# Every fourth mask product on GpSimd, x blocks normalised ahead, store buffers for the last V tiles, gate tiles ended ahead of head changes

### What is the reference?

```python
def _branch_inputs(x, pos, norm_g, w_in, ln_g, ln_b):
    z = _rms_norm(x, norm_g) @ w_in
    q, k, v, ga, u, vc, gb = jnp.split(z, SPLITS, axis=-1)
    q = _rope(q.reshape(hs), pos)
    k = _rope(k.reshape(hs), pos)
    v = v.reshape(hs)
    u = jax.nn.gelu(u)
    vc = _layer_norm(jax.nn.gelu(vc), ln_g, ln_b)
    return q, k, v, ga, u, vc, gb
...
    for window, d in ((128, 1), (512, 4), (2048, 16)):
        s = jnp.einsum('brnqhk,brnshk->brnhqs', qb, kcat) * scale
        mask = (band[None] & has_prev)[None, None, :, None]
        p, lse = _softmax_lse(s, mask)
        o = jnp.einsum('brnhqs,brnshk->brnqhk', p, vcat)
        outs.append(o); lses.append(lse)
    return _combine(outs, lses)
...
    mixed = einsum('gts,bcsgk->bctgk', tril(w_s), chunks of vc) + b_s
    a = o_attn * silu(ga)
    c = u * mixed * silu(gb)
    y = _rms_norm(x + jnp.concatenate([a, c], axis=-1) @ w_out, final_g)
```

### What was edited?

The mask product of each unit with number 3 modulo 4 is done by GpSimd, with a semaphore of its own; the copies of the sampled queries move from ahead of the list to its first four units, and one memset moves to GpSimd. In `order_p` blocks 0 to 3 are normalised and transposed ahead of the first tile, and three weight loads are issued earlier. The last 8 V tiles get a bf16 buffer each. In `order_a` the number of gate chunks per unit is set so that no gate tile is open at 'XC', and the unit after it takes a whole tile.

```diff
@@ -79,6 +79,7 @@
 VSCR_OF = {k: i for i, k in enumerate(VSCR)}
+VRING = 40
 OWN = [k for k in KVT if TILES[k][1] >= 16]
@@ -119,14 +120,14 @@
         if p < 4:
-            while st['t'] <= (min(b + 1, 7) if k < FIRST_MID and p == 0 else b):
+            while st['t'] <= (3 if k < 3 else min(b + 1, 7) if k < FIRST_MID and p == 0 else b):
                 build(st['t'])
...
                 build(st['t'])
-        if k in (3, 8, 14):
-            ev.append(('W', (3, 8, 14).index(k) + 1))
+        if k in (1, 6, 12):
+            ev.append(('W', (1, 6, 12).index(k) + 1))
         ev.append(('N', k))
@@ -138,6 +139,8 @@
             ev.append(('PG', 0))
+        if k == LAST_OF_P[0]:
+            ev.append(('V1', 0))
         if k == LAST_OF_P[8] + 1:
@@ -179,11 +182,28 @@
 NQS = 16
+STRETCH = ((5, 22), (5, 20), (6, 20), (5, 20), (6, 20), (5, 20), (6, 20), (5, 18))
+
+
+def chunk_counts(scored):
+
+
+    out = []
+    for h, (tiles, n) in enumerate(STRETCH):
+        u0, c0 = len(out), out[-1] if out else 0
+        w = [0.0 if h and i == 0 else 1.0 + (0.7 if u0 + i in scored else 0.0) for i in range(n)]
+        if h:
+            w[1] = sum(w[2:]) * 16.0 / (16 * tiles - 16)
+        out += [c0 + int(round(16 * tiles * sum(w[:i + 1]) / sum(w))) for i in range(n)]
+    return out
+
+
 def order_a():
     chunks = [(g, j) for g in range(NFIRST, NG - 1) for j in range(16)]
-    scored = [4 + 9 * n for n in range(NQS)]
-    share = [1.0 + (0.7 if u in scored else 0.0) + (3.8 if u % 20 == 3 and u > 20 else 0.0) for u in range(160)]
+    scored = [6 + 9 * n for n in range(NQS)]
+    upto = chunk_counts(scored)
+    assert upto[159] == len(chunks)
     ev, gpos, late, made = [], 0, [], 0
@@ -199,7 +219,7 @@
             made += 1
-        n = int(round(len(chunks) * sum(share[:u + 1]) / sum(share)))
+        n = upto[u]
         while gpos < n:
@@ -220,6 +240,7 @@
         if h >= 1 and i == LAG - 1:
+            assert made == len(late) and gpos % 16 == 0
             ev.append(('XC', h - 1))
@@ -232,6 +253,8 @@
             ev.append(('WO', h - 1))
+        if u < 4:
+            ev.append(('QB', u))
         if gpos >= 16 * (GPIECE_LAST[5] + 1 - NFIRST) and ('WO', 9) not in ev:
@@ -250,6 +273,7 @@
 ORDERA = order_a()
+SP_AHEAD = {e[1]: sum(f[0] == 'SP' for f in ORDERA[:n]) for n, e in enumerate(ORDERA) if e[0] == 'QK'}
 SLOTS = [(e[0], e[1]) for e in ORDERA if e[0] in ('QK', 'SQ')]
@@ -340,6 +364,8 @@
         assert A.p <= r_mark
+        A.p = aq_mark + 1024
+        vbf += [A.bf(768).rearrange("p (h a c) -> p h a c", h=4, a=3) for _ in range(8)]
         A.p = r_mark
@@ -527,6 +556,10 @@
             return 16 if n < 4 else 16 * ((n - 4) // 2 + 2)
+
+        def vbuf(v):
+
+            return vbf[v % 2] if v < VRING else vbf[2 + v - VRING]
         def own_src(b):
@@ -649,6 +682,9 @@
             return a.rearrange("p (z r i) -> p z i r", z=2, r=8)
+
+        def on_pool(u):
+            return u % 4 == 3
         def unit_mask(u):
@@ -773,7 +809,10 @@
                         E.wait_ge(s_vin[2], 48 * (hp + 1))
-                    E.wait_ge(s_pt, u + 1)
+                    if on_pool(u):
+                        E.wait_ge(s_ptg, u // 4 + 1)
+                    else:
+                        E.wait_ge(s_pt, u - (u + 1) // 4 + 1)
                     for e in range(2):
@@ -796,7 +835,7 @@
                     E.wait_ge(s_kc[it % 2], 16 * (it // 2 + 1))
-                    E.wait_ge(s_qs, 11)
+                    E.wait_ge(s_qs, 10)
                     n = SLOT_OF['SQ', it]
@@ -900,9 +939,12 @@
                                 E.wait_ge(s_v1, 2)
-                            if v >= 2:
+                            if v == VRING:
+                                E.wait_ge(s_xn, 25)
+                                E.wait_ge(s_v1, 10)
+                            if 2 <= v < VRING:
                                 E.wait_ge(s_vs[v % 2], 16 * (v // 2))
-                            E.activation(out=vbf[v % 2][:, :, 0:3:2, :], in_=nbank(k).rearrange("p (h e c) -> p h e c", h=4, e=2), func=AF.Copy).then_inc(s_vbf, 1)
+                            E.activation(out=vbuf(v)[:, :, 0:3:2, :], in_=nbank(k).rearrange("p (h e c) -> p h e c", h=4, e=2), func=AF.Copy).then_inc(s_vbf, 1)
                             if k not in OWN_OF:
@@ -926,6 +968,8 @@
                             E.wait_ge(s_tr, 25)
+                        if pos == 1 and hh == 0:
+                            E.wait_ge(s_vx, 16 * (len(VSCR) - VRING))
                         if pos >= 2 and hh == 0:
@@ -1163,16 +1207,18 @@
                     gate_multiply(E, n - 2)
-            E.memset(KTsP.rearrange("p h t -> p (h t)"), 0.0).then_inc(s_qs, 1)
-            E.wait_ge(s_qs, 2)
-            for b in range(4):
-                E.tensor_copy(out=QsBD[0:64, b, :, 0:4], in_=QTA[0:64, :, 1024 + 4 * b:1028 + 4 * b]).then_inc(s_qs, 1)
-                E.tensor_copy(out=QsBD[64:128, b, :, 4:8], in_=QTA[64:128, :, 1024 + 4 * b:1028 + 4 * b]).then_inc(s_qs, 1)
-            E.tensor_copy(out=KTsP[:, :, 0:16], in_=KTs).then_inc(s_qs, 1)
             E.wait_ge(s_mkin, 16)
...
             for ev in ORDERA:
-                if ev[0] == 'QZ':
+                if ev[0] == 'QB':
+                    b = ev[1]
+                    if b == 0:
+                        E.wait_ge(s_qs, 1)
+                        E.wait_ge(s_qks, 1)
+                        E.tensor_copy(out=KTsP[:, :, 0:16], in_=KTs).then_inc(s_qs, 1)
+                    E.tensor_copy(out=QsBD[0:64, b, :, 0:4], in_=QTA[0:64, :, 1024 + 4 * b:1028 + 4 * b]).then_inc(s_qs, 1)
+                    E.tensor_copy(out=QsBD[64:128, b, :, 4:8], in_=QTA[64:128, :, 1024 + 4 * b:1028 + 4 * b]).then_inc(s_qs, 1)
+                elif ev[0] == 'QZ':
                     hp, n = ev[1], ev[2]
@@ -1189,7 +1235,7 @@
                     E.tensor_copy(out=by_token(num[0:64, :]), in_=by_number(XY[0:64, 0, :])).then_inc(s_yc, 1)
-                elif ev[0] == 'QK':
+                elif ev[0] == 'QK' and not on_pool(ev[1]):
                     u = ev[1]
@@ -1285,7 +1331,7 @@
                     if p == 1:
-                        E.wait_ge(s_xn, 5)
+                        E.wait_ge(s_xn, 4)
                     if p == 2:
@@ -1315,6 +1361,10 @@
                         E.tensor_tensor(out=of[o % 3][0:nt, :], in0=rt_[0:nt, :], in1=rtmp_[0:nt, :], op=ALU.add).then_inc(s_rof, 1)
+                elif ev[0] == 'V1':
+                    E.wait_ge(s_xn, 25)
+                    for q in range(2, 10):
+                        E.memset(vbf[q][:, :, 1, :], 1.0).then_inc(s_v1, 1)
                 elif ev[0] == 'PG':
@@ -1325,6 +1375,7 @@
                     elif ev[1] == 1:
+                        E.memset(KTsP.rearrange("p h t -> p (h t)"), 0.0).then_inc(s_qks, 1)
                         E.wait_ge(s_nat, LAST_OF_P[8] + 1)
@@ -1350,7 +1401,18 @@
             for ev in ORDERA:
-                if ev[0] == 'CK':
+                if ev[0] == 'QK' and on_pool(ev[1]):
+                    u = ev[1]
+                    if SP_AHEAD[u]:
+                        E.wait_ge(s_sout, 2 * SP_AHEAD[u])
+                    if u > 3:
+                        E.wait_ge(s_ptg, u // 4)
+                    if u == 3:
+                        E.wait_ge(s_mkin, 16)
+                        E.wait_ge(s_mtin, 16)
+                    E.wait_ge(s_exp, SLOT_OF['QK', u] + 1)
+                    E.tensor_tensor(out=PTf[u % (LAG + 1)], in0=PTf[u % (LAG + 1)], in1=unit_mask(u), op=ALU.mult).then_inc(s_ptg, 1)
+                elif ev[0] == 'CK':
                     E.wait_ge(s_qk, SLOT_OF['SQ', ev[1] - 2] + 1)
@@ -1361,6 +1423,7 @@
                     E.wait_ge(s_sos, it + 1)
+                    E.wait_ge(s_ptg, max([u // 4 + 1 for u in range(3, 160, 4) if SP_AHEAD[u] <= it]))
                     for e in range(2):
@@ -1419,11 +1482,12 @@
                         E.wait_ge(s_vbf, v + 1)
-                        E.dma_start(out=vscr[h4:h4 + 4, n * 128:n * 128 + 128, :].rearrange("h t c -> t h c"), in_=vbf[v % 2].rearrange("p h a c -> p h (a c)")).then_inc(s_vs[v % 2], 16)
+                        E.dma_start(out=vscr[h4:h4 + 4, n * 128:n * 128 + 128, :].rearrange("h t c -> t h c"), in_=vbuf(v).rearrange("p h a c -> p h (a c)")).then_inc(s_vs[v % 2] if v < VRING else s_vx, 16)
                 elif ev[0] == 'CI':
...
                     for q in range(2):
-                        E.wait_ge(s_vs[q], 16 * 24)
+                        E.wait_ge(s_vs[q], 16 * VRING // 2)
+                    E.wait_ge(s_vx, 16 * (len(VSCR) - VRING))
                     for q in range(3):
```

More of the change, by code:

```diff
@@ L453, in build_program @@
         s_vs = sems("vscr_landed", 2)
+        s_vx = sem("vscr_last_landed")
         s_vf = sem("vf_done")
@@ L475, in build_program @@
         s_qs = sem("qsbd_done")
+        s_qks = sem("ktsp_zeroed")
         s_vin = sems("v_in", 3)
@@ L490, in build_program @@
         s_pt = sem("pt_done")
+        s_ptg = sem("pt_gpsimd_done")
         s_pv = sem("pv_done")
```

### Where does the old version spend its time?

How to read it: one execution, slowest core, us unless ns; L and a number is a source line. 1 busy time by engine, 2 the same in 40 slices (tenths; PEclk the granted TensorE clock), 3 DMA queues, 4 the chain that set the end, 5 groups by cost and what they waited for, 6 DMA issues and landing times.

```text
span 1058.4 us, 18921 instructions; the slowest of 8 cores (1044.2 to 1058.4 us)
## 1 busy us (share of the span) xinstructions
PE 948.2 (90%) x6296; PEld 515.9 (49%) x6296; DVE 546.8 (52%) x865; ACT 422.1 (40%) x702; POOL 217.3 (21%) x211
## 2 busy tenths in 40 slices
PE   3569999899999998699879999888988987999997
PEld 2234444455555443244446544565655665644443
DVE  3466402455566574026751376776755765624334
ACT  3353222445545522245422223466555764712112
POOL 1123300121224374012220153022201211100000
PEclk9889999999999999999989999999988998999999
DMA  9485823345346319940089075489999996625332
GB/s 221 116 189 79 144 73 88 107 108 150 109 121 187 118 52 180 185 119 1 1 131 194 6 108 80 91 137 194 188 195 183 172 181 145 142 101 219 141 123 85
DMA packets 99551, 136.62 MB, mean 129 GB/s; under 512 B 38369, under 2 KB 81633, under 8 KB 94177
## 3 DMA queue, kind: packets, MB, share of 16 engines
q0 software_dynamic: 45184, 55.62, 34.9%
q1 hardware_dynamic: 51906, 75.52, 23.5%
q10 hardware_dynamic: 2368, 4.26, 1.1%
HBM read 164.40 MB, written 26.54 MB: 180 GB/s over the span
## 4 chain that ended last, share of the span: by engine, by line
PE 65%; DMA 15%; DVE 9%; ACT 5%; issue 4%; POOL 1%; DVEq 0%; ACTq 0%; SPq 0%; POOLq 0%
PE ps L714 35%; PE ps L852 12%; DMA arena<-vscr 6%; PE ps L712 5%; PE ps L792 5%; DMA vscr<-arena 3%; DMA arena<-w_in 3%; PE ps L779 2%; PE ps L760 2%; DMA arena<-cvt 2%; PE ps L681 2%; PE ps L724 1%; DVE arena L1101 1%; DMA arena<-x_halo 1%; DVE arena L1088 1%
## 5 line engine op out<-in xcount | busy, mean ns | idle before, releaser
L714 PE MATMUL ps<-arena 128*128 128x512 bf16 (+1 forms) x2144 | 485.8, 383 | 22.2 <-ACTq L920 13.1
L714 PEld LDWEIGHTS ps<-arena 128*128 128x128 bf16 (+1 forms) x2144 | 206.0, 98 | 266.8 <-issue 39.0
L1309 POOL TENSOR_TENSOR arena<-arena 128x512 f32<-128x512 f32 (+1 forms) x68 | 101.9, 1499 | 344.0 <-ACT arena L897 343.9
L792 PE MATMUL ps<-arena 128*128 128x344 bf16 (+1 forms) x704 | 138.5, 324 | 10.8 <-DVE arena L1025 10.5
L967 ACT ACTIVATE arena<-ps 128x512 bf16<-128x512 f32 x160 | 95.5, 598 | 86.7 <-PE ps L760 85.3
L852 PE MATMUL ps<-arena 128*128 128x512 bf16 (+1 forms) x576 | 124.6, 379 | 1.7 <-DVE arena L1191 1.7
L1087 DVE TENSOR_TENSOR arena<-arena 128x256 f32<-128x256 f32 (+1 forms) x68 | 68.4, 1007 | 105.5 <-ACT arena L897 103.1
L1195 DVE TENSOR_TENSOR arena<-arena 128x512 bf16<-128x512 bf16 x160 | 67.0, 423 | 60.5 <-ACT arena L967 58.8
L884 ACT ACTIVATE arena<-ps 128x512 bf16<-128x512 bf16 (+1 forms) x68 | 39.0, 574 | 147.7 <-PE ps L724 147.1
L792 PEld LDWEIGHTS ps<-arena 128*128 128x128 bf16 x704 | 68.6, 101 | 45.3 <-issue 14.9
L852 PEld LDWEIGHTS ps<-arena 128*128 128x128 bf16 (+1 forms) x576 | 55.8, 97 | 70.3 <-issue 2.4
(11 more groups left out here) (126 smaller groups left out, 852.7 us busy)
## 6 DMA issues: line engine op xcount, KB each, us to landing
arena<-w_in POOLq DMA_DIRECT2D x9, 2048.0 KB, 22.5
arena<-x_halo SPq DMA_DIRECT2D x16, 1024.0 KB, 8.3
arena<-x_own SPq DMA_DIRECT2D x16, 1024.0 KB, 5.9
vscr<-arena SPq DMA_DIRECT2D x48, 192.0 KB, 2.8
arena<-w_in POOLq DMA_DIRECT2D x8, 1024.0 KB, 18.5
arena<-ckt POOLq DMA_DIRECT2D x16, 512.0 KB, 14.4
arena<-cvt POOLq DMA_DIRECT2D x16, 512.0 KB, 10.8
y_own<-arena SPq DMA_DIRECT2D x8, 1024.0 KB, 4.1
```

What stands on the lines that cost most here:

```text
L714: ins = E.matmul(out=nbank(k)[0:nt, :], lhsT=xnT[:, j, t0:t0 + nt], rhs=W[:, j, :], start=(j == 0), stop=(j == 15))
L792: ins = E.matmul(out=gbank(g), lhsT=WG[w % 3][:, j, cs:cs + 128], rhs=xnT[:, j, t0:t0 + nt], start=(j == 0), stop=(j == 15))
L1309: E.tensor_tensor(out=rt_.rearrange("p (h f) -> p h f", h=8)[0:nt], in0=raw_.rearrange("p (h f) -> p h f", h=8)[0:nt], in1=C, op=ALU.mult) ...
```

### How fast was the old version?

| | before |
|---|---|
| three runs | 1071.11, 1072.54 and 1164.14 us, median 1072.54 |
| profiled execution | 1059.97 us |
| its span on the slowest core | 1058.4 us |
| spans of the 8 cores | 1044.2 to 1058.4 us |
| TensorE, VectorE, ScalarE, GpSimd busy | 90%, 52%, 40%, 20% |
| granted TensorE clock, 8 cores | 0.968 to 0.973 |
| chain that ended last | PE 65%, DMA 15%, DVE 9%, ACT 5% |

### Faster or slower?

Run time went down by 1.0%.

| | before | after |
|---|---|---|
| median | 1072.09 us (4 runs) | 1059.06 us (4 runs) |
| runs | 1071.11, 1072.54, 1164.14, 1071.63 | 1056.79, 1156.33, 1057.64, 1060.48 |
| ratio, 95% interval | | 0.990 (0.986 to 0.994) |
| profiled execution | 1059.97 us | 1056.79 us |
| VectorE, GpSimd busy | 546.8, 217.3 us | 548.3, 269.9 us |

The kernel became 1.0% faster, 13 us by the medians; the forecast was 26. The two runs above 1150 us are left out of the ratio; in the one of the kernel after, one die had a granted clock of 0.83 to 0.85.

A forecast was written before the change was run, and what follows sets the result against it. TensorE, busy 90% of the span, was taken as the bound, so only its idle stretches could be won back: 13 + 9 + 6 + 2 - 2 = 28 us, 1072.5 - 28 = about 1045; predicted 1046 us, range 1031 to 1062.

The forecast's parts named there:

- Start: First x blocks: of TensorE's 19.1 us of waits for normalised blocks, some 13 us go; competing weight loads keep the rest.
- V tail: Last V tiles: eight own store buffers remove TensorE's 13.1 us of waits behind V copies, counted as 9 us gained.
- Head changes: Gate matmuls at head changes: of 10.5 us waiting for VectorE's gate product, 6 us go with tiles ended beforehand.
- Query copies: Copies of the sampled queries, moved behind the first products: about 2 us gained, an estimate.
- GpSimd's products: Forty of 160 mask products on GpSimd slow VectorE's products beside them; counted as 2 us lost.
- The strongest way to the other side: VectorE, held 44 us by GpSimd, delays mask and gate products; TensorE waits 22 us, time about 1067 us.

### Why was the prediction right in direction and wrong in size?

The main cause of the gain is the earlier start: with x blocks 0 to 3 normalised and transposed ahead of the first tile, the first tile no longer waits 4.2 us for VectorE's copy of a transposed block, and the last x block is transposed 5.4 us earlier after the first matmul (353.4 to 348.0 us in the mean of 8 cores), 6.2 us earlier with that edit alone. The second part is the copies of the sampled queries, moved behind the first products: from the first scores to the first product with V 4.9 us instead of 7.3. These two parts alone gave 0.994 (0.988 to 1.000) of the time before, the whole change 0.990 (0.986 to 0.994). Nothing else in the change shortened its stage. The prediction added up 28 us, which is 1044.5 us, and was put down as 1046.

- **Start, forecast 13 us, measured 5 to 6.** The direction was right, but the step that failed is that 13 of the 19 us of waits for normalised x blocks would go. They stayed: 18.6 us before and 17.9 after up to the eighth block, in the mean of 8 cores. The part behind the first two tiles fell from 13.3 to 7.2 us, and the part ahead of them rose from 5.3 to 10.7, because the two moved transposes wait there instead, on an engine that works in order; the tiles ended 3.9 us later. What went is a wait that the prediction did not name, the first tile's 4.2 us for VectorE's copy, and 0.6 us for weights. I blamed the rest on weight loads that compete with x; with these loads issued late again the last x block was transposed at 346.9 us instead of 348.0, so that reason was wrong. That the chain of buffer, square and normalise behind each x block sets the pace was not tested.
- **V tail, forecast 9 us, measured none.** This step failed. The waits behind the V copies fell from 9.6 to 2.6 us in the mean of 8 cores, and those behind the gelu of vc rose from 7.1 to 15.3. The stage from the last transposed block to the last mixing product took 177.3 us with ten buffers, 176.4 before and 177.4 (on four cores) with the eight added buffers taken out of the changed kernel. Layer norm cannot begin until the last store has landed. That store was issued 10.7 us earlier (73.2 instead of 83.9 us after the last transposed block) and had landed 2.1 us later (92.0 instead of 89.9): beside three weight loads of 2 MB a 192 KB store took 15.3 us. I had named that condition and still counted most of the removed wait.
- **Head changes, forecast 6 us, measured none.** This step failed too. The gate matmuls' waits for the gate product fell from 10.8 us to 0.3 in the mean of 8 cores. But the waits for the accumulator copies rose from 6.2 to 11.8 and those of the sampled product for the gate product from 1.8 to 6.6. With the old chunk counts put back in the changed kernel, the old waits returned (10.5, 6.7 and 2.4) and the stretch of the units was 245.7 us instead of 249.3. The accumulator copies do not come later than before: they end 4.10 us after a pair's last product with V, 4.16 before. TensorE has less to do until then, 2.58 us instead of 3.17, as the one gate tile of 2.55 us is all that was kept for the change, and over seven changes that is 4 of the 5.6 us. The gate product of the closed tile does stand ahead of the copies on VectorE, but the second copy waits in most changes for the scalar engine's logarithm behind a table load of 1.28 us. The waits of TensorE for loads of V and of the sampled cache differ too: 12.4 to 14.7 us in the four kernels with the new counts, 6.1 to 10.4 in the four with the old. Why these and the sampled product's waits grew was not followed.
- **Query copies, forecast 2 us, measured 2.4.** Right: the copies of the sampled queries no longer stand ahead of the first mask products on VectorE.
- **GpSimd's products, forecast a loss of 2 us, measured 1 to 4.** Direction right. TensorE waits 3.1 us for GpSimd, on every core. With all mask products on VectorE again the stretch of the units was 4.0 us shorter, and the waits in it other than those for DMA fell by 4.4 (27.2 to 22.8 us, mean of 8 cores). VectorE's busy time did not fall: 546.8 us before, 548.3 after. GPSIMD Engine Reference, section 4.1 Engine selection, of the Trainium skill puts a two-input elementwise operation on GpSimd at about twice VectorE's time; here it was more, 1218 against 423 ns.
- **The strongest way to the other side**, TensorE waiting 22 us for VectorE held by GpSimd, did not come. VectorE's products grew by 43 ns in the mean, 120 times, which is 5 us of an engine that is half idle, not 44.

What stays open: the stages of the profiles add up to 5 us of gain and the medians of the timed runs to 13. The kernel before took 1059.97 us in its profiled execution, with 0.968 to 0.973 as the granted clock of its cores, 12 us below the median of its timed runs. In 24 later runs, beside kernels with parts of the change, it took 1058.6 to 1065.5 us in the eight runs in which every core had a granted clock of 0.96 or more; in the other 16, from 1065.6 us up, some core had less than 0.95. The clocks of its first runs of 1071 to 1073 us are not on record. The three counted runs of the changed kernel had 0.96 or more on every core and took 1056.8 to 1060.5 us. So at equal clock the gain is probably 3 to 5 us (the means are 1061.8 and 1058.3 us, the stages give 5), and most of the 13 is likely the clock, which is not shown. By the same measure the early start alone took 1054.3 and 1056.7 us, and the changed kernel 1051.0 and 1052.1 without GpSimd's products and 1049.1 and 1053.8 with the old chunk counts, so the other parts of the change may have cost time; these are few runs, and not all were taken together. And in the unit stretch the parts do not add: 247.6, 246.1 and 247.8 us with neither GpSimd's products nor the new counts, 245.7 with the first alone, 245.3 with the second alone, 249.3, 248.1 and 250.2 with both (the last two with weights issued late and with two store buffers). That they cost something together is seen in three kernels; why either alone comes out below neither was not settled, and a difference of 2 us lies within the spread of cores. Waits for V and cache loads differ from 6 to 15 us between these kernels and blur it.

### What carries over to other kernels?

Before a removed wait is counted, look for the next event that the same data must reach: here the last store's landing, with or without more buffers, opened layer norm. On an engine that works in order, work moved forward pushes back what it overtakes; count both. And when work is moved to free one wait, ask what it covered where it stood: here the copies at a head change took as long as before, and TensorE had less to do meanwhile.

### What did the runs show of the hardware?

GpSimd holds VectorE's two-input product. VectorE and GpSimd timelines of core 5 after the change, one line each:

```profile
681.21 1.37 DVE L1241 TENSOR_TENSOR arena<-arena 128x512 bf16<-128x512 bf16 x1
```

```profile
681.06 1.24 POOL L1414 TENSOR_TENSOR arena<-arena 128x512 bf16<-128x512 bf16 x1
```

The VectorE product that started 0.15 us after GpSimd's took 1.37 us instead of about 0.42 and ended 0.28 us after it. In the first phase of the kernel before, a VectorE product beside a GpSimd product of 1.51 us took 1.50 us, and 0.41 without one. GPSIMD Engine Reference, section 1 Specifications, of the Trainium skill says that GpSimd shares its SBUF interfaces with VectorE and contends with VectorE instructions that have two SBUF inputs; the trace agrees. What I had not expected is how seldom it strikes: the mean of the 120 products that stayed on VectorE rose by a tenth only, from 423 to 466 ns. Why the two engines met so seldom was not tested.

The granted clock can differ between cores of one die in one execution: in the profile of the changed kernel with two store buffers it was 0.81 over 500 to 540 us on cores 2, 3, 6 and 7 and 0.91 to 0.96 on cores 0, 1, 4 and 5, with the same instructions.
